# Constants on another DMA queue, casts after x, and two reordered streams of TensorE work in a two-layer trunk

**Profile.** One profiled execution on the slowest core, in us unless ns is written; L12 is line 12 of the kernel. 1 busy time (PEld: TensorE's weight loads), 2 busy tenths in 40 slices (PEclk: granted clock), 3 DMA queues, 4 the chain that ended last, 5 costly groups with the idle time before them and its releaser, 6 DMA issues.

```text
span 1819.6 us, 25398 instructions; the slowest of 8 cores (1812.4 to 1819.6 us)
## 1 busy us (share of the span) xinstructions
PE 1653.9 (91%) x8408; PEld 769.0 (42%) x8408; DVE 797.7 (44%) x1066; ACT 870.5 (48%) x1630; POOL 95.0 (5%) x100
## 2 busy tenths in 40 slices
PE   4689889998899999999999988786799999999998
PEld 2344434442444444444444434343354444444443
DVE  4367764443773152340523256565595233141322
ACT  4545568889673152340523446667795122131321
POOL 0000000100020000000000020101000000000000
PEclk9799989999999999999999999898899999999999
DMA  9899999999996454463455000002324363453632
GB/s 236 145 125 103 137 127 108 108 105 178 162 155 203 162 167 147 162 208 141 165 181 173 24 1 1 1 0 93 97 96 167 140 208 147 163 195 143 209 144 111
DMA packets 81328, 242.73 MB, mean 133 GB/s; under 512 B 7713, under 2 KB 52018, under 8 KB 62642
## 3 DMA queue, kind: packets, MB, share of 16 engines
q1 hardware_dynamic: 32754, 186.74, 30.3%
q0 software_dynamic: 48448, 54.37, 26.1%
HBM read 272.87 MB, written 61.34 MB: 184 GB/s over the span
## 4 chain that ended last, share of the span: by engine, by line
PE 75%; ACT 9%; issue 6%; DVE 5%; DMA 4%; SPq 1%; DVEq 0%; ACTq 0%; POOL 0%; POOLq 0%
PE psum L910 24%; PE psum L879 22%; PE psum L815 4%; PE psum L699 3%; PE psum L993 3%; PE psum L798 3%; ACT arena L1112 2%; PE psum L853 2%; PE psum L943 2%; PE psum L957 2%; PE psum L627 1%; PE psum L686 1%; PE psum L712 1%; ACT arena L1295 1%; DMA x_tm<-x 1%
## 5 line engine op out<-in xcount | busy, mean ns | idle before, releaser
L879 PE MATMUL psum<-hT,wbuf 128*128 128x512 bf16 x2048 | 447.7, 380 | 1.7 <-DVE arena L1694 1.7
L910 PE MATMUL psum<-wbuf,mixT 128*128 128x512 bf16 x2048 | 443.3, 379 | 0.0
L910 PEld LDWEIGHTS psum<-wbuf,mixT 128*128 128x128 bf16 x2048 | 200.4, 98 | 241.6
L879 PEld LDWEIGHTS psum<-hT,wbuf 128*128 128x128 bf16 x2048 | 199.7, 98 | 239.9 <-issue 3.6
L1717 DVE TENSOR_TENSOR mixT<-ftmp 128x512 bf16<-128x512 f32 x256 | 176.3, 692 | 245.8 <-ACT ftmp L1316 245.7
L1316 ACT ACTIVATE ftmp<-psum 128x512 f32<-128x512 f32 x256 | 152.0, 597 | 261.6 <-PE psum L879 260.8
L1262 ACT ACTIVATE arena<-psum,ncum_p 128x512 bf16<-128x512 f32 (+1 forms) x320 | 172.4, 660 | 34.2 <-PE psum L798 18.0
L815 PE MATMUL psum<-arena,x_tm 128*128 128x512 bf16 (+1 forms) x320 | 110.6, 346 | 13.7 <-ACT arena L1262 10.5
L853 PE MATMUL psum<-wbuf,mixT 128*128 128x512 bf16 x512 | 119.5, 390 | 1.4 <-issue 1.4
L1333 ACT ACTIVATE arena<-psum 128x512 bf16<-128x512 f32 x32 | 19.1, 597 | 199.7 <-PE psum L910 199.7
L1702 DVE TENSOR_TENSOR arena<-psum,arena 128x512 f32<-128x512 f32 x32 | 22.1, 692 | 199.6 <-ACT arena L1333 199.6
(11 more groups left out here) (187 smaller groups left out, 1844.3 us busy)
## 6 DMA issues: line engine op xcount, KB each, us to landing
wbuf<-wsb SPq DMA_DIRECT2D x139, 1024.0 KB, 5.9
wsb<-w_up POOLq DMA_DIRECT2D x16, 1024.0 KB, 47.0
wsb<-w_dn POOLq DMA_DIRECT2D x16, 1024.0 KB, 52.3
x_tm<-x SPq DMA_DIRECT2D x28, 512.0 KB, 17.8
xsp<-x_tm SPq DMA_DIRECT2D x15, 512.0 KB, 9.0
x_tm<-xsp SPq DMA_DIRECT2D x15, 512.0 KB, 13.5
wsb<-w_in POOLq DMA_DIRECT2D x7, 1024.0 KB, 38.7
out<-x_tm POOLq DMA_DIRECT2D x12, 512.0 KB, 7.3
```

The source lines that it names most:

```text
L879: ins = e.matmul(banks[(2, 0, 1)[f % 3]][:, :], lhsT=wb(i)[:, c, tok(f % 4)], rhs=hT[:, c, blk(n)], start=(c == 0), stop=(c == 7))
L910: ins = e.matmul(banks[4 + t4][:, :], lhsT=uT[:, f, tok(t4)], rhs=wb(i)[:, f8, :], start=(fg == 0 and f8 == 0), stop=(fg == 3 and f8 == 7))
```

**Old kernel.**

| | before |
|---|---|
| time, median of 3 (us) | 1820.96 (1819.73 to 1916.35) |
| profiled execution, its time (us) | 1821.14 |
| its span, slowest core (us) | 1819.6 |
| TensorE (PE) busy (us) | 1653.9 |
| ScalarE (ACT) busy (us) | 870.5 |
| VectorE (DVE) busy (us) | 797.7 |
| share of the chain that ended last: PE, ACT, DMA | 75%, 9%, 4% |
| granted clock of the cores' TensorE | 0.964 to 0.967 |

**Reference program.**

```python
h = rmsnorm(x, norm_w[0, 0])
g_q, g_k, g_v, g_r, g_a, f_q, f_k, f_v, f_f = _split(h @ w_in_even, EVEN_SIZES)
# gated linear attention: chunks of 64 tokens, 4 heads
log_a = log_sigmoid(g_a @ w_a_up + b_a) / 16
cum = cumsum(log_a, axis=in_chunk); total = cum[:, :, -1]
inc = einsum('bcshk,bcshv->bchkv', g_k * exp(total - cum), g_v)
state = exp(total) * state + inc                     # over chunks
o = einsum('bcthk,bchkv->bcthv', g_q / 8, states)
out_a = o * rsqrt(mean(o * o) + EPS) * norm_w * silu(g_r)
# forgetting attention: 8 heads of 64, causal
cumf = cumsum(log_sigmoid(f_f + b_f))
s = f_q @ f_k.T / 8 + (cumf[q] - cumf[k])
out_b = softmax(where(q >= k, s, -inf)) @ f_v
x = x + rmsnorm(concat(out_a, out_b) @ w_out, norm_w[0, 1])
x = x + rmsnorm(square(relu(rmsnorm(x, norm_w[0, 2]) @ w_up)) @ w_down, norm_w[0, 3])
# the second layer: chunked attention and a gated recurrence, then the same MLP
```

**Patch.** The row of the first norm and the four small constants are asked for on ScalarE's queue at its start, no longer on SyncE's between tiles of x. GpSimd's casts of three first weights wait for all 16 tiles of x, no longer for the first 8. In a gated tile `gla_sum` stands right after `gla_inc` of the next tile, the square on ScalarE at the end of the tile before, the root right after the next gate, and `gla_apply` a tile earlier. The projections of the forgetting part's second block move ahead of its stage, between the last sums; all later ones are given out as single matmuls over the steps (224 in all, by the table `FEED`), each group of eight in the banks 0 and 1 in turn.

```diff
@@ -318,14 +318,26 @@
         LAG = 3
         B0 = [FSTEP.index((b // 4, b % 4, 0, 0)) for b in range(16)] + [N_QK]
 
-        PROJ = {B0[0] + 1: (1, 0), B0[0] + 4: (1, 1), B0[1] + 1: (2, 0), B0[1] + 5: (2, 1), B0[1] + 9: (3, 0), B0[1] + 13: (3, 1),
-                B0[2] + 4: (4, 0), B0[2] + 10: (4, 1), B0[2] + 16: (5, 0), B0[2] + 21: (5, 1),
-                B0[3] + 3: (6, 0), B0[3] + 10: (6, 1), B0[3] + 17: (7, 0), B0[3] + 24: (7, 1)}
-        for _hp in (2, 3):
-            _b = 4 * _hp - 4
-            PROJ.update({B0[_b + 1] + 4: (4 * _hp, 0), B0[_b + 1] + 10: (4 * _hp, 1), B0[_b + 2] + 5: (4 * _hp + 1, 0), B0[_b + 2] + 15: (4 * _hp + 1, 1),
-                         B0[_b + 3] + 3: (4 * _hp + 2, 0), B0[_b + 3] + 10: (4 * _hp + 2, 1), B0[_b + 3] + 17: (4 * _hp + 3, 0), B0[_b + 3] + 24: (4 * _hp + 3, 1)})
-        assert len(PROJ) == 30
+        TAILG = [(0, 0), (1, 0), (0, 1), (1, 1)]
+        GROUPS = [(j, which) for j in range(2, 16) for which in range(2)]
+        GORDER = {g: i for i, g in enumerate(TAILG + GROUPS)}
+        FEED = [0] * N_QK
+        _due = [B0[j] - 2 for j, which in GROUPS]
+        _need = [8 * (i + 1) for i in range(28)]
+        _at, _given = 0, 0
+        while _given < 224:
+            _i = max((i for i in range(28) if _need[i] > _given), key=lambda i: ((_need[i] - _given) / max(1, _due[i] - _at), -i))
+            for _K in range(_at, max(_due[_i], _at + 1)):
+                _w = (_need[_i] - _given) * (_K + 1 - _at) // max(1, _due[_i] - _at) - (_need[_i] - _given) * (_K - _at) // max(1, _due[_i] - _at)
+                FEED[_K] += _w
+            _at, _given = max(_due[_i], _at + 1), _need[_i]
+        assert sum(FEED) == 224
+        FED = [sum(FEED[:K]) for K in range(N_QK + 1)]
+        EVAC_AT = {}
+        for _i, _g in enumerate(GROUPS):
+            _K = min(K for K in range(N_QK) if FED[K + 1] >= 8 * (_i + 1))
+            assert _K < B0[_g[0]], (_g, _K)
+            EVAC_AT.setdefault(_K, []).append(_g)
 
 
         CA_UNITS = []
@@ -360,7 +372,7 @@
             if i == LFV:
                 return S["fvp"], NT
             if i in (LFQ, LFK):
-                return S["fp"], 2 * 15 + (i - LFQ) + 1
+                return S["fp"], 31 + (i - LFQ)
             if i == LCV:
                 return S["cvp"], 16
             if i == LG:
@@ -407,7 +419,6 @@
                     e.dma_start(out=xsp[tok(tt), :], in_=x_tm[:, tt, :]).then_inc(S["xst"], 16)
 
             x_tile(0)
-            norm_w(wpr0, 0, 0, "wpr")
             raw_half(0)
             for tt in range(1, 4):
                 x_tile(tt)
@@ -415,10 +426,6 @@
             raw_half(2)
             for tt in range(4, 8):
                 x_tile(tt)
-            e.dma_start(out=idf[:, :], in_=consts_d[0:8, 0:8]).then_inc(S["small"], 16)
-            e.dma_start(out=wa_f[0:17, :], in_=wa_aug_d[:, :]).then_inc(S["small"], 16)
-            e.dma_start(out=fbf_p[:, :], in_=fbf_d[:, :]).then_inc(S["small"], 16)
-            e.dma_start(out=gnw, in_=gnw_d[:, :]).then_inc(S["small"], 16)
             for tt in range(8, 10):
                 x_tile(tt)
             for i in (2, 1, 0):
@@ -519,11 +526,11 @@
             e.dma_start(out=waf[:, :, :], in_=waf_d[:, :].rearrange("p (k n) -> p k n", k=8)).then_inc(S["fw"], 16)
             for tt in range(8):
                 pool.wait_ge(s_x0[tt], 16)
+            for n in range(2, NB):
+                pool.wait_ge(s_x[n], 64)
             e.dma_start(out=wh(LQK, 1), in_=whf_d[3]).then_inc(w_at(LQK)[0], 16)
             cast(LV)
             cast(LFV)
-            for n in range(2, NB):
-                pool.wait_ge(s_x[n], 64)
             for i in range(len(CONV)):
                 convert(i)
 
@@ -680,24 +687,29 @@
                     pe.wait_ge(S["fv"], tt)
                 else:
                     pe.wait_ge(S["ncum"], 1)
-                if tt > 4:
-                    pe.wait_ge(S["gln"], tt - 4)
+                if tt >= 4:
+                    pe.wait_ge(S["gln"], tt - 3)
                 for c in range(8):
                     ins = e.matmul(banks[7][:, :], lhsT=hT[:, c, tok(tt)], rhs=wb(LFV)[:, c, :], start=(c == 0), stop=(c == 7))
                 ins.then_inc(S["fvp"], 1)
 
-            def fox_proj(j, which):
+            def fox_proj_one(j, which, c):
                 hp, n = j // 4, j % 4
                 i = (LFQ, LFK)[which]
                 pe.wait_ge(*w_at(i))
-                if j:
-                    pe.wait_ge(S["fqk"], 4 * (j - 1) + 2 * which + 2)
+                g = GORDER[j, which]
+                if g >= 2:
+                    pe.wait_ge(S["fqk"], 2 * (g - 1))
                 else:
                     pe.wait_ge(S["kd"], NT)
                     pe.wait_ge(S["vb"], NT)
+                ins = e.matmul(banks[g % 2][:, :], lhsT=wb(i)[:, c, tok(hp)], rhs=hT[:, c, blk(n)], start=(c == 0), stop=(c == 7))
+                if c == 7:
+                    ins.then_inc(S["fp"], 1)
+
+            def fox_proj(j, which):
                 for c in range(8):
-                    ins = e.matmul(banks[which][:, :], lhsT=wb(i)[:, c, tok(hp)], rhs=hT[:, c, blk(n)], start=(c == 0), stop=(c == 7))
-                ins.then_inc(S["fp"], 1)
+                    fox_proj_one(j, which, c)
 
             def r_head(n, hd):
                 i = 4 * n + hd
@@ -763,6 +775,8 @@
             for tt in range(NT):
                 gla_inc(tt, 0)
                 gla_inc(tt, 1)
+                if tt >= 4:
+                    gla_sum(tt - 4, tt)
                 if tt + 1 < NT:
                     gla_tri(tt + 1)
                     gla_k(tt + 1)
@@ -772,11 +786,13 @@
                 fox_v(tt)
                 gla_o(tt, 0)
                 gla_o(tt, 1)
-                if tt >= 4:
-                    gla_sum(tt - 4, tt + 1)
+            gla_sum(12, NT)
+            fox_proj(1, 0)
+            gla_sum(13, NT)
             fox_proj(0, 1)
-            for k in range(12, 16):
-                gla_sum(k, NT)
+            gla_sum(14, NT)
+            fox_proj(1, 1)
+            gla_sum(15, NT)
 
 
             def fox_qk(K):
@@ -785,7 +801,7 @@
                 diag = kt >= 4 * qb
                 b = 2 + K % 4
                 pe.wait_ge(s_qr[hp % 2][qb], 32 * (hp // 2 + 1))
-                pe.wait_ge(S["fqk"], 4 * (4 * hp + qb) + 4)
+                pe.wait_ge(S["fqk"], 2 * GORDER[4 * hp + qb, 1] + 2)
                 pe.wait_ge(S["ones"], 3 if hp else 2)
                 if K >= 4:
                     pe.wait_ge(S["pt"], K - 3)
@@ -794,6 +810,7 @@
                     pe.wait_ge(S["E2"], NT)
                     pe.wait_ge(S["S32"], 128)
                     pe.wait_ge(S["oe"], 32)
+                    pe.wait_ge(S["gln"], 16)
                 p = hp % 2
                 ins = e.matmul(banks[b][:, c0:512], lhsT=ka[p][0:65, hl, tok(kt)], rhs=qa[p][0:65, hl, qb * 512 + c0:(qb + 1) * 512], start=True, stop=(not diag))
                 if diag:
@@ -816,10 +833,10 @@
                          start=(kt == 0), stop=(kt == 4 * qb + 3)).then_inc(S["pv"], 1)
 
             for K in range(N_QK + LAG):
-                if K in PROJ:
-                    fox_proj(*PROJ[K])
                 if K < N_QK:
                     fox_qk(K)
+                    for m in range(FED[K], FED[K + 1]):
+                        fox_proj_one(*GROUPS[m // 8], m % 8)
                 if K >= LAG:
                     fox_pv(K - LAG)
 
@@ -1146,6 +1163,11 @@
                     pre_squares(0, 0, tt, x_tm[:, tt, :], junk0[tt % 2])
                 pre_root(0, 0, 4 * n, 4 * n + 4)
 
+            e.dma_start(out=wpr0, in_=nw_d[0:1, :].broadcast_to([128, D])).then_inc(S["wpr"], 16)
+            e.dma_start(out=idf[:, :], in_=consts_d[0:8, 0:8]).then_inc(S["small"], 16)
+            e.dma_start(out=wa_f[0:17, :], in_=wa_aug_d[:, :]).then_inc(S["small"], 16)
+            e.dma_start(out=fbf_p[:, :], in_=fbf_d[:, :]).then_inc(S["small"], 16)
+            e.dma_start(out=gnw, in_=gnw_d[:, :]).then_inc(S["small"], 16)
             act.wait_ge(S["warm"], 1)
             e.activation(out=ys0[:, :], in_=ys0[:, :], func=AF.Square).then_inc(S["warm"], 1)
             act.wait_ge(S["warm"], 2)
@@ -1230,16 +1252,14 @@
             for tt in range(NT):
                 if tt + 1 < NT:
                     gla_gate(tt + 1)
-                if tt >= 5:
-                    gla_root(tt - 5)
                 if tt >= 4:
-                    gla_sq(tt - 4)
+                    gla_root(tt - 4)
                 if tt + 1 < NT:
                     gla_v(tt + 1)
                 fox_v(tt)
                 gla_out(tt)
-            gla_root(11)
-            gla_sq(12)
+                if tt >= 3:
+                    gla_sq(tt - 3)
             gla_sq(13)
             gla_root(12)
             gla_sq(14)
@@ -1611,19 +1631,20 @@
                 gla_chain(tt, 1)
                 if tt + 1 < NT:
                     gla_kd(tt + 1)
-                if tt >= 5:
-                    gla_apply(tt - 5)
+                if tt >= 4:
```

(18 more changed lines are left out.)

**After the run.** Change in run time: -0.78%.

The change makes the kernel 0.8% faster: the ratio to before is 0.9922, with a 95% interval of 0.9905 to 0.994, and the profiled execution took 1804.58 us (1821.14 before). In some executions of every kernel here (three of the five of after, whose median is therefore 1980.59 us) two or more cores were granted a lower clock and ended 20 us or more later; executions with a whole die of four like this are left out of the ratios, most with a pair are still in those of the experiments and widen them.

What follows compares the result with a forecast made beforehand. Bounds: x's arrival at the start, TensorE with one ScalarE answer per gated tile, ScalarE's exponentials held by projection bursts in forgetting. Terms -13 + 5 - 14 - 3 = -25 us gave 1796 us, range 1780 to 1811.

Steps and rivals of the forecast that it cites:

- the gated term: Gated tiles: TensorE's sum now waits for ScalarE's square, losing about 0.4 us per tile, 5 us in twelve.
- the 3 us at the start of the forgetting stage: Start of the forgetting stage: two projections move into a wait for weights, gaining 3 us.
- Start: Kernel start: constants land early, x tiles 10 to 15 come sooner without casts on the DMA, gaining 13 of 20.88 us.
- Forgetting: Forgetting stage: single projections instead of bursts of eight stop keeping ScalarE's exponentials waiting, gaining 14 us over some 160 us.
- The rival: Forgetting: TensorE is the true limit, singles break its pipeline, a weights wait eats the early start; 1822 us, slower 0.03.

**Why the prediction was right in its direction and its range, and wrong in two terms.**

**The main cause.** The kernel gained 14 us because two stretches became shorter, the forgetting stage by 16.2 us (single projection matmuls no longer hold up the scores that ScalarE waits for) and the start by 11.1 us (casts no longer run beside the loads of x), and a third, the gated tiles, became longer by 10.5 us (the sum waits for a square). Runs show each of them. With the forgetting part's changes alone the 320 exponentials took 201.0 us instead of 216.9 us, and the span was 12.7 us under that of before on the same chip. With the casts' new order alone the gated stage began at 109.2 us where it began at 117.8 us with a start as before on that chip, and the span was 5.4 us under before's. With only the gated tiles' order put back, the span was 23.3 us under before's instead of 14.5 us, and the ratio to before 0.9868 instead of 0.9922. The two gains alone make 18.1 of these 23.3 us; where the other 5.2 us come from when both are made was not tried.

**The sum.** The prediction was 1796 us, from -13 + 5 - 14 - 3 = -25 us. The direction and the range (1780 to 1811 us) held; of the 25 us, 14 came. The largest error is the gated term (10.5 us for 5), then the 3 us at the start of the forgetting stage, of which 0.2 us came. That the forgetting stage gave 2.2 us more than counted hides that the start gave 1.9 us less.

**Gated tiles: right mechanism, half the size.** The step said that the sum would now wait for the square behind two copies and lose about 0.4 us per tile, 5 us in all. The mechanism was the true one: with the sum alone moved behind the next key projection a tile fell from 6.95 to 5.84 us. But the tile had grown by 0.68 us, and the stretch by 10.5 us. Four things were missed. The step's own numbers (the sum 1.05 us later, 0.5 us of state update ahead of it) give 0.55 us, not 0.4. The sum began at 150.24 us, 0.26 us after the square's end, while the estimate set the one to the other. Ten tiles of the stretch at 0.68 us, and one that before had no sum in it (5.49 us, now 7.15 us), make 8.5 us. And behind the repeated waits of 1.57 us came one of 2.05 us (a tile of 7.54 us) and a fall of the granted clock (a tile of 8.42 us), some 2 us more. With the sum moved, or the order put back, the clock stayed at 1.00 there.

**Start: nearly right in size, wrong in two of its three causes.** The step gave 13 us, of the 20.88 us wait for x, to three causes: constants landing early, tiles of x asked for 5 us sooner, and casts no longer sharing the DMA. It measured 11.1 us, and the third cause has nearly all of it: with the casts alone moved, the stage began 0.2 to 0.8 us behind kernels with the whole change of the start on the same chip. That the sum of the three came near is in part luck. The 19.02 us that the chain gave to the constant gnw was a near tie: the matmul that it held back began at 37.08 us before and at 36.51 us after, because the matmuls ahead of it on TensorE end only there. The last six tiles of x were asked for only 1.1 us sooner and not 5 us, from 36.35 us instead of 37.44 us. A chain names the wait that ended last, not how far behind the next one is.

**Forgetting: right, and a new wait behind it.** The step said that bursts of eight projections keep ScalarE waiting and that singles would win 14 us. It measured 16.2 us. The idle time ahead of the exponentials fell by 23.0 us in the median over the cores; 6.7 us of that came back as a wait of ScalarE's block-end logarithms for VectorE's copies (2.0 us before, 8.7 us after), which the step did not have and no run took away. With the same groups issued as bursts at the same steps the stage took 231.6 us. The rival, that TensorE at 18.73 of 20 us was the true limit, falls: its busy time stayed (18.73 and 18.53 us) and ScalarE's rose (17.62 to 18.45 us). So 18.7 us of busy time in 20 us, counted up to the modelled ends, was no full engine. The other parts of that rival did not show either: the 3.12 us for which TensorE waited for weights ahead of this stage on the slowest core before are gone on the slowest core of after. The Trainium skill, page "TensorE: Matmul & The Clock Gate", Part 3, section "The mechanism", says that matmuls start and end strictly in program order; the trace agrees with what follows from it, since a score behind a burst waits for the burst (ScalarE idle 32.4 us with bursts, 11.0 us with singles, on the same core).

**Three us at the stage's start did not come.** The step moved two projections into a wait for weights and counted 3 us; 0.2 us came. From the last key projection of the gated stage to the first exponential took 22.6 us before and 22.4 us after. The wait was filled, but four projections instead of two now lie ahead of the first score, and two of them ran mostly at the lower clock (2.78 and 3.20 us for eight matmuls that take 1.73 us at the higher level).

**What stays open.** The 2.2 us lost between the last exponential and the MLP lie within the spread over the cores (67.1 to 70.9 us before, 69.2 to 74.3 us after) and came with none of the parts alone (70.2 us both with the casts' order alone and with the forgetting part's changes alone, 69.5 us before); the wait there is for the MLP's norm row, 17.19 us on one core of after and 13.90 us on one of before. Its cause was not tried.

**What to carry to other kernels.**

Work for an engine that another engine waits on goes in single instructions between the answers, not in bursts: the same 224 matmuls, done at the same steps, made the stage 30.9 us longer in eights, part of it by a lower clock. When one wait is taken away, look at what the engine waits for next: here 6.7 of 23.0 us went to a wait for VectorE. When an operation moves earlier on one engine, list what its operand still has to pass on the other; a sum that moves ahead of its operand only moves the wait to a place with less to hide it. Hold back bulk transfers that are needed late while the loads that start the kernel are on their way, and before a wait in the chain is counted as a gain, look for the one that ends just before it.

**What was not expected of the hardware.**

TensorE's granted clock fell in the gated stage on every core of after: to 0.91 to 0.93 over 150 to 170 us on seven cores and to 0.91 over 130 to 150 us on the eighth. The sum, the matmul that stands behind ScalarE's square, waited 1.57 us in each tile of 6.95 us ahead of it, and never longer than 2.05 us on the core shown. Where the sum waited about 0.62 us in tiles of 6.27 us (before, and with the old order put back) or 0.24 to 0.92 us in tiles of 5.84 to 6.34 us (with the sum moved), the clock stayed at 1.00 on all eight cores over 110 to 190 us.
